# Units outside the ring split over experts 9 and 22, list and bias product moved in front of expert 17

**Profile.** How to read it: one execution, slowest core, us unless ns; L and a number is a source line. 1 busy time by engine, 2 the same in 40 slices (tenths; PEclk the granted TensorE clock), 3 DMA queues, 4 the chain that set the end, 5 groups by cost and what they waited for, 6 DMA issues and landing times.

```text
span 1264.9 us, 16755 instructions
## 1 busy us (share of the span) xinstructions
PE 1204.5 (95%) x6737; PEld 565.8 (45%) x6737; DVE 381.9 (30%) x839; ACT 195.5 (15%) x364; POOL 35.3 (3%) x78
## 2 busy tenths in 40 slices
PE   5999999999999999999999999999999999999997
PEld 2777789988533333333333333333333333333332
DVE  1676983253422121111122222211222211121112
ACT  2340213201212111111111011111111111111102
POOL 3000210030000000000000000000000000000000
PEclk9999999999999999999999999999999999999998
DMA  9998322297899999999999699999999999999994
GB/s 346 343 321 298 101 68 74 102 375 284 330 429 428 431 426 429 431 426 428 431 427 428 277 431 428 427 429 428 427 430 430 427 428 429 427 429 429 427 428 192
DMA packets 67166, 464.19 MB, mean 367 GB/s; under 512 B 7959, under 2 KB 31150, under 8 KB 42046
## 3 DMA queue, kind: packets, MB, share of 16 engines
q1 hardware_dynamic: 64254, 458.19, 87.9%
q0 software_dynamic: 1504, 4.75, 1.1%
q10 hardware_dynamic: 1376, 0.79, 0.2%
HBM read 462.37 MB, written 1.34 MB: 367 GB/s over the span
## 4 chain that ended last, share of the span: by engine, by line
PE 57%; DMA 41%; DVE 1%; SPq 1%; issue 1%; ACT 0%; DVEq 0%
DMA ring<-in_expert_w_gu 38%; PE bank L1315 22%; PE bank L1363 6%; PE bank L695 4%; PE bank L720 4%; PE bank L1155 2%; PE bank L1215 2%; PE bank L1247 2%; PE bank L1376 2%; DMA ring<-in_w_mod 2%; PE bank L647 1%; PE bank L835 1%; PE bank L1265 1%; DMA ring<-in_w_o 1%; PE bank L1347 1%; PE bank L1036 1%
## 5 line engine op out<-in xcount | busy, mean ns | idle before, releaser
L1315 PE MATMUL bank<-ring,gate 128*64 128x512 f32 x2016 | 457.7, 609 | 29.6 <-DMA ring<-in_expert_w_gu 28.8
L1315 PEld LDWEIGHTS bank<-ring,gate 128*64 128x64 f32 x2016 | 143.3, 140 | 339.6 <-issue 292.3
L1363 PE MATMUL bank<-ring,pmT 128*64 128x512 f32 x992 | 219.7, 595 | 3.0
L2162 DVE TENSOR_SCALAR gate<-bank 128x512 f32<-128x512 f32 x32 | 22.1, 692 | 386.1 <-PE bank L1315 386.1
L1363 PEld LDWEIGHTS bank<-ring,pmT 128*64 128x64 f32 x992 | 70.8, 137 | 130.5 <-issue 130.5
L1682 ACT ACTIVATE corr<-gate 128x512 f32<-128x512 f32 x32 | 20.1, 629 | 659.5 <-DVE gate L2162 659.5
L2178 DVE TENSOR_TENSOR kk<-bank,spare 128x512 f32<-128x512 f32 x32 | 22.1, 692 | 229.1 <-PE bank L1363 229.1
L1247 PE MATMUL bank<-bt,vt 128*64 128x512 f32 x264 | 62.5, 593 | 0.0
L695 PE MATMUL bank<-hnT,ring 128*128 128x256 f32 x256 | 55.9, 379 | 0.0
L720 PE MATMUL bank<-hnT,ring 128*128 128x256 f32 x240 | 54.9, 383 | 0.1
L695 PEld LDWEIGHTS bank<-hnT,ring 128*128 128x128 f32 x256 | 48.5, 190 | 6.5
(11 more groups left out here) (380 smaller groups left out, 995.8 us busy)
## 6 DMA issues: line engine op xcount, KB each, us to landing
ring<-in_expert_w_gu SPq DMA_DIRECT2D x125, 2048.0 KB, 20.6
ring<-in_expert_w_down SPq DMA_DIRECT2D x62, 2048.0 KB, 21.5
ring<-in_w_mod SPq DMA_DIRECT2D x24, 1024.0 KB, 10.5
ring<-in_w_in SPq DMA_DIRECT2D x17, 1024.0 KB, 9.4
ring<-in_w_o SPq DMA_DIRECT2D x4, 1024.0 KB, 7.0
more<-in_expert_w_down SPq DMA_DIRECT2D x2, 1024.0 KB, 7.2
ring<-in_w_pool_out SPq DMA_DIRECT2D x2, 1024.0 KB, 6.8
ring<-in_w_rwkv_out SPq DMA_DIRECT2D x2, 1024.0 KB, 13.8
```

The source lines that it names most:

```text
L1315: last = mm(b[h * SLOTS:(h + 1) * SLOTS, :], xg[:, 2 * (u % 2) + i, u // 2, :], w(u, i, j)[:, h * 512:(h + 1) * 512], start=False, stop=(u ...
L1363: last = mm(DN[h * SLOTS:(h + 1) * SLOTS, :], actT[:, i, u, :], w(GU_UNITS + u, i // 2, i % 2)[:, h * 512:(h + 1) * 512], start=(u == 0 an ...
L2162: v.tensor_scalar(gsb, banks[4][:, :], LIMIT, None, ALU.min).then_inc(S("g_ready"), 1)
```

**Old kernel.**

| what | value |
|---|---|
| median of three runs | 1264.65 us (1263.91 to 1265.47) |
| profiled execution, its own time and its span | 1267.22 us, 1264.9 us |
| TensorE matmul busy | 1204.5 us (95%) |
| VectorE, ScalarE busy | 381.9 us, 195.5 us |
| read from HBM | 462.37 MB |
| waits of TensorE for up-projection units from 430 us on | 28.8 us, 21 times |
| share of the chain that ended last: TensorE, transfers | 57%, 41% |

**Task.**

```python
def moe(h, lp):
    ...
    out = jnp.zeros((B * T, D), jnp.float32)
    for e in range(N_EXPERTS):
        gu = xt @ lp['expert_w_gu'][e] + lp['expert_b_gu'][e]
        glu = jnp.minimum(gu[:, :D_FF], SWIGLU_LIMIT)
        lin = jnp.clip(gu[:, D_FF:], -SWIGLU_LIMIT, SWIGLU_LIMIT)
        act = glu * jax.nn.sigmoid(SWIGLU_ALPHA * glu) * (lin + 1.0)
        out = out + combine[:, e:e + 1] * (act @ lp['expert_w_down'][e] + lp['expert_b_down'][e])
    return out.astype(h.dtype).reshape(B, T, D)
```

**Patch.** Units 2 and 3 outside the ring now belong to expert 9, units 4 and 5 to expert 22. At each of these two experts two slots of the ring take units of the next expert. The list and the bias product stand in front of expert 17. Loops over the experts are cut at these places, so the code of an expert stands more often in the program. The early loads into the memory outside the ring keep their order and size.

```diff
-ONCE = (2, 3, 4, 5)
-MIDDLE = 12
+ONCE = {9: (2, 3), 22: (4, 5)}
+FIRST, SECOND = ONCE
+MIDDLE = 17
...
-            src = unit_src(MIDDLE, u)
+            src = unit_src(FIRST if u in ONCE[FIRST] else SECOND, u)
...
-        with sp.Fori(1, MIDDLE) as it:
+        def after(e, units, of):
+
+            for u in units:
+                sp.wait_ge(S("chunk_used"), NU * e + u + 1)
+                expert_unit(of, u)
+
+        def around(e):
+
+            others = [u for u in range(NU) if u not in ONCE[e]]
+            after(e - 1, others, e)
+            after(e - 1, ONCE[e], e + 1)
+            after(e, others, e + 1)
+
+        with sp.Fori(1, FIRST) as it:
             expert(it, it)
-        for u in range(NU):
-            sp.wait_ge(S("chunk_used"), (MIDDLE - 1) * NU + u + 1)
-            expert_unit(MIDDLE + 1 if u in ONCE else MIDDLE, u)
-        for u in range(NU - len(ONCE)):
-            sp.wait_ge(S("chunk_used"), MIDDLE * NU + u + 1)
-            expert_unit(MIDDLE + 1, u)
-        with sp.Fori(MIDDLE + 2, NE - 1) as it:
+        around(FIRST)
+        with sp.Fori(FIRST + 2, SECOND) as it:
+            expert(it, it)
+        around(SECOND)
+        with sp.Fori(SECOND + 2, NE - 1) as it:
             expert(it, it)
...
-        with pe.Fori(0, MIDDLE) as it:
-            expert(it, ahead=0)
-        expert(MIDDLE, from_once, once_in)
+        with pe.Fori(0, FIRST) as it:
+            expert(it, ())
+        expert(FIRST, (), ONCE[FIRST])
+        with pe.Fori(FIRST + 1, MIDDLE) as it:
+            expert(it, ONCE[FIRST])
 
         list_mm()
         down_bias()
-        with pe.Fori(MIDDLE + 1, NE - 1) as it:
-            expert(it)
+        with pe.Fori(MIDDLE, SECOND) as it:
+            expert(it, ONCE[FIRST])
+        expert(SECOND, ONCE[FIRST], ONCE[SECOND])
+        with pe.Fori(SECOND + 1, NE - 1) as it:
+            expert(it, ONCE[FIRST] + ONCE[SECOND])
...
-        with dve.Fori(0, MIDDLE + 1) as it:
+        with dve.Fori(0, MIDDLE) as it:
             expert(it, it, it + 1)
...
-        with dve.Fori(MIDDLE + 1, NE - 1) as it:
+        with dve.Fori(MIDDLE, NE - 1) as it:
             expert(it, it, it + 1)
```

More of the change, by code:

```diff
@@ L1307, in from_once @@
         def from_once(u, i, j):
-            return once[u][i][j] if u in ONCE else from_ring(u, i, j)
+            return once[u][i][j]
         def up_part(u, b, j, w):
@@ L1317, in up_part, with unit_in, once_in, expert @@
             return last
[L1319 to L1330, removed]
+        def unit_in(it, u, skipped):
+            pe.wait_ge(S(f"slot{2 * u}_full"), it * 16 + 16 * (FRONT_USES[2 * u] + 1 - (u in skipped)))
+        def once_in(u):
+            pe.wait_ge(S(f"slot{2 * u + 1}_full"), 16 * (FRONT_USES[2 * u + 1] + (3 if u == 3 else 2)))
+        def expert(it, skipped, outside=()):
             pe.wait_ge(S("xg_ready"), it + 1)
             for u in range(GU_UNITS):
-                full(it, u, ahead)
+                if u in outside:
+                    once_in(u)
+                else:
+                    unit_in(it, u, skipped)
+                w = from_once if u in outside else from_ring
                 last = up_part(u, G, 0, w)
@@ L1339, in expert @@
             for u in range(2, GU_UNITS):
-                up_part(u, L, 1, w).then_inc(S("chunk_used"), 1)
+                up_part(u, L, 1, from_once if u in outside else from_ring).then_inc(S("chunk_used"), 1)
             pe.wait_ge(S("sel_ready"), it + 2)
@@ L1359, in expert @@
             for u in range(DN_UNITS):
-                full(it, GU_UNITS + u, ahead)
+                if GU_UNITS + u in outside:
+                    once_in(GU_UNITS + u)
+                else:
+                    unit_in(it, GU_UNITS + u, skipped)
+                w = from_once if GU_UNITS + u in outside else from_ring
                 for i in range(4):
```

**After the run.** Run time went down by 0.86%.

The kernel after takes 1254.43 us, median of four runs (1254.14 to 1254.70), against 1265.06 us for four runs of the kernel before: ratio 0.9914, 95% interval 0.9897 to 0.9932. It is faster by 10.6 us; 1253.6 us was forecast.

What follows compares the result with a forecast made beforehand. The prediction took the weight stream to bound the kernel from about expert 6 on. Taking 11.1 us of idle transfers off 1264.65 us gave 1253.6 us, range 1251.5 to 1257.0.

Steps and rivals of the forecast that it cites:

- What bounds the kernel: From about expert 6 to the end: the weight stream, 29.4 us per expert, sets the time; TensorE needs only 27.16 us.
- 19.6 us of skipped units and 6.1 us of list and bias product: At expert 12 and right behind it: together the stream gains 25.7 us on TensorE, more than the ring can take in.
- 11.1 us off the end: Transfers idle from 680 to 740 us, 4.77 MB short: this 11.1 us comes off the kernel's end.
- The slack, given as 14.6 us: Lead the ring absorbed around expert 12: 25.7 - 11.1 = 14.6 us; each lead after the change is below it.
- The lead is used up in time: Leads of 9.8, 6.1 and 9.8 us at experts 9, 17, 22 are used up before the next and before expert 31.
- The rival of a break at each hand-over, 1275.7 us: At both hand-over experts the broken issuing order runs the stream dry for 11.1 us, giving 1275.7 us; slower had chance 0.03.
- More copies of the code: Added copies of the expert's code have 2.2 us per expert to hide in.

**Why the prediction was right, and what it mis-sized.**

The main cause of the gain is shown: the weight stream, which sets the time from about expert 6 on, stood idle for 10.5 us behind expert 12, since four skipped units at once, with the list and the bias product right behind them, put it further ahead than the ring could take in; after the change it stands idle for 0.4 us. Through the idle time of the kernel before, the sync engine waited 29.3 us for a slot that TensorE still had to read; its longest such wait after the change is 16.3 us. The measured time fell by 10.6 us, from 1265.06 to 1254.43 us.

- **What bounds the kernel.** The prediction took the stream as the limit: 29.4 us for an expert's six units against 27.16 us of TensorE. The trace after holds 427 to 430 GB/s in every 31 us slice from 345 us to the last but one, and experts that wait start 29.36 to 29.38 us apart. The Trainium skill ("HBM Reference", Specifications (TRN2)) puts a core that streams alone at about 425 GB/s, bounded by its DMA engines; the trace agrees with 428.
- **The ring takes in about 15 us, and the rest is lost.** The prediction added 19.6 us of skipped units and 6.1 us of list and bias product, and took the slack as their sum less the idle time. With the four units left at expert 12 and only the list moved, the transfers were idle for 4.6 us, where 4.5 had been worked out, and the kernel took 0.9953 of the time before. So neither half is the cause alone: the skip by itself overflows, and the list made it worse by 5.9 us (10.5 less 4.6).
- **The split is what pays; the list's place then matters little.** With the units split and the list kept at expert 13, the idle time was 0.5 us and the ratio 0.9915, the same as with the whole change (0.9914). The two halves of the change don't add: the move is worth 5.9 us with the skip unsplit, and nothing that was measured once it is split.
- **The size that missed: 11.1 us off the end.** The prediction took this term from the bytes missing in two 30 us stretches. Counted by the landing of units, from one wait of TensorE for an expert's unit 3 to another, the stream was idle for 10.5 us before and 0.4 us after, so 10.1 us could be recovered. That puts 1264.65 - 10.1 at 1254.6 us, beside the measured 1254.43; the forecast was 1253.6. That 1254.6 fits to 0.2 us is luck in part, as the interval of the ratio is over 2 us wide to either side.
- **The slack, given as 14.6 us.** By landings it is 15.2 us before (25.7 less 10.5) and 15.0 us with only the list moved (19.6 less 4.6). With the units split and the list right behind the first pair of skipped units, 2.6 us were lost out of a lead of 15.8 us: 9.8 us of skipped units, and two experts of 32.05 and 28.31 us, 6.0 us over twice 27.16. That looks like a slack of 13.2 us, but the prediction's kind of sum leaves out a delay of TensorE just in front of the skip: the last 24 up-projection products of the expert ahead took 7.07 us there at a mean granted clock of 0.76, and 5.37 us at 1.00 in the other two traces. With these 1.7 us the lead is 17.5 us and the slack 14.9. All three places then agree on about 15 us, by this sum; no run changed the number of slots.
- **The lead is used up in time.** TensorE gains 2.2 us per expert on the stream, by which the prediction had each lead last 4.5 experts from 9, 3 from 17 and 4.5 from 22. The chain shows four experts without a wait from 9, two from 17, and four from 24, not 22: units 4 and 5 are skipped behind the up projection, so TensorE still waited for unit 3 of experts 22 and 23. That step of the prediction was off by two experts. It cost nothing with expert 28 already waiting again, but it has a price near the end: with the second pair at expert 28 the kernel took 1261.36 us, against 1255.47 us in the same session for the kernel with the pairs at 9 and 22 and the list in front of 13.
- **The rival of a break at each hand-over, 1275.7 us.** It would have the break in the order of issue empty the stream at both experts, whatever the amount. At expert 9 the break is there: the sync engine's longest wait for a slot of the down projection grew from 6.6 to 15.6 us. But the transfers already issued covered it, and through both hand-overs the stream ran at 428 GB/s.
- **More copies of the code.** The prediction let them hide in the 2.2 us that TensorE has to spare per expert. TensorE's waits from 400 us on are 22.4 us for up-projection units and 1.2 us for the list's operands, against 28.8 and 1.2 before; no new wait shows.

**What to carry to other kernels.**

When a kernel is bound by a stream through a ring, loads taken out of the stream are worth their full time only if the ring can take in the lead: add up, in us, what is skipped and what else delays the consumer around it (a stretch at the lower clock too), compare with the idle time of the transfers, and spread the skipped loads so that each lead is below the slack. Leave as many steps behind each as it takes the consumer to use the lead up (here 9.8 us at 2.2 us a step), and count them from the first unit that arrives earlier, not from the step that skipped. A pause of the consumer, like the list here, cost nothing that was measured where little lead was left (in front of experts 13 and 17 of the split kernel), and 5.9 us right behind the four skipped units.

**What the runs showed of the hardware that was not expected.**

TensorE's clock after a wait for weights differs from expert to expert. The last 24 of an expert's 64 up-projection products, which stand behind the wait for its unit 3, take 5.37 us or 7.07 us. Two such stretches, the last expert's before and after the change, have mean granted clocks of 0.76 and 1.00 (third column from the right):

```profile
1237.30:1244.36 7.06, 7.06 (x26) 2.32 (x28) 1.38 (x2) 0.63 (x1) 0.00 (x0) 0.76 1.00 425
```

```profile
1226.26:1231.63 5.37, 5.37 (x26) 1.92 (x28) 1.38 (x2) 0.63 (x1) 0.00 (x0) 1.00 1.03 439
```

The Trainium skill ("TensorE: Matmul & The Clock Gate", Part 1: The HAM clock gate) has two levels, 1.2 and 2.4 GHz; by that, 1.00 is the upper one and 0.76 a stretch that was in both. TensorE had waited 1.98 us in front of the first and 0.28 us in front of the second. The wait alone doesn't decide it: expert 8 of the kernel after also waited 1.98 us and took 5.37 us. What does stays open here.

In the middle of the kernel the stream hides these 1.7 us. In the last expert nothing does, and just in front of a skip they add to the lead. The two profiled spans differ by 12.7 us (1264.9 less 1252.2): 11.0 us come from the earlier start at 1226.26, of which 10.1 us are the stream's idle time and 0.9 us were gained ahead of expert 8, and 1.7 us from the clock in this last piece. That is more than the 10.6 us between the medians; whether the other runs of the kernel before kept the full clock in their last expert is not known, since only one execution of it was profiled.
